# First token block of a decoder layer: own buffers for four tiles, weights on a second queue, constants turned behind unit 1

## The diff under test

The four tiles of step 0 get buffers of their own (the two of xin, and the two halves of v), sums and roots of their own, and two banks each (turned_first). The position weights are loaded into xres, not v. The gain and weight units 0 and 1 are loaded from ScalarE's queue. TensorE enters step 0 right after the four tiles are turned, waits for each tile's halves within unit 0, and runs the products of units 0 to 3 tile by tile (t outside, kk inside). The constants are turned behind unit 1 into banks 4, 5 and 7; VectorE copies them behind unit 3's split, and TensorE waits for the copies at unit 4 and for the mask at unit 7. The first load into xres for w_out waits until the position weights are turned.

```diff
@@ -177,6 +177,8 @@
         xres = sb("xres", [P, D])
         ssx = sb("ssx", [P, 2])
         rx = sb("rx", [P, 2])
+        ssx_first, rx_first = sb("ssx_first", [P, ST]), sb("rx_first", [P, ST])
+        x_first = [xin[:, 0], xin[:, 1]] + [v[:, a:a + 2].rearrange("p a n -> p (a n)") for a in (0, 2)]
         ssv = sb("ssv", [P, ST, HEADS])
         rv = sb("rv", [P, ST, HEADS])
         ssy = sb("ssy", [P, 2 * ST])
@@ -194,6 +196,7 @@
         pool_passed, sp_passed = sem("pool_passed"), sem("sp_passed")
         const_in, pool_const, halo_zero = sem("const_in"), sem("pool_const"), sem("halo_zero")
         x_in = [sem(f"x_in{b}") for b in range(2)]
+        x_first_in = [sem(f"x_first_in{t}") for t in range(ST)]
         x_sq, x_ms, x_r, x_scaled = sem("x_sq"), sem("x_ms"), sem("x_r"), sem("x_scaled")
         xT_ps, hT_hi_done, hT_lo_done = sem("xT_ps"), sem("hT_hi_done"), sem("hT_lo_done")
         v_gelu, v_sq, v_ss, v_ms, v_r, v_done = [sem(n) for n in (
@@ -227,6 +230,9 @@
 
         def is_first(i):
             return isinstance(i, int) and i == 0
+
+        def turned_first(t):
+            return bank[:, 2 * t:2 * t + 2, :].rearrange("p b (k n) -> p (b k) n", n=P)
 
 
         @block.sync
@@ -257,6 +263,8 @@
                     if is_first(i) and 0 <= k < KD:
                         if k:
                             sp.wait_ge(wo_lo_done, k)
+                        else:
+                            sp.wait_ge(ws_turned, 1)
                         sp.dma_start(xres[:], w_out[0, k * P:(k + 1) * P, :]).then_inc(wo_in, 16)
                 if is_first(i):
                     sp.wait_ge(wo_lo_done, KD)
@@ -274,15 +282,12 @@
                     sp.dma_start(x1[bass.ds(row, P), :], xres[:]).then_inc(x1_out, 16)
                     wait_apart(sp, sp_passed, (x1_out, done))
 
-            load_x(0, 0)
-            load_x(0, 1)
-            sp.dma_start(gain[:], ins["g_mix"].broadcast_to((P, D))).then_inc(gain_in, 16)
-            load_x(0, 2)
-            load_x(0, 3)
-            sp.dma_start(v[:, 0:2, :].rearrange("p a (h s) -> p (a h) s", s=CHUNK),
+            for t in range(ST):
+                sp.dma_start(x_first[t], x[0, t * P:(t + 1) * P, :]).then_inc(x_first_in[t], 16)
+            sp.dma_start(xres[:].rearrange("p (h s) -> p h s", s=CHUNK),
                          ins["w_s"][0].rearrange("h t s -> t h s")).then_inc(ws_in, 16)
-            load_unit(0, 0)
-            load_unit(0, 1)
+            sp.sem_inc(x_in[0], 16 * ST // 2)
+            sp.sem_inc(x_in[1], 16 * ST // 2)
             for name in COLS:
                 n = ins[name].shape[1] // P if name != "conv_w" else CONV_K * CONV // P
                 src = ins[name].rearrange("a (k p) -> (a k) p", p=P) if name != "conv_w" else \
@@ -350,7 +355,7 @@
             pool.sem_inc(yb_done, 1)
             pool.sem_inc(x_r, 2)
             for t in range(ST):
-                norm_x(0, t)
+                inverse_root(ssx_first[:, t:t + 1], rx_first[:, t:t + 1], D, x_sq, x_ms, x_r, t + 1, 1)
 
             pool.wait_ge(ws_copied, 1)
             pool.affine_select(out=wsT[:], in_=wsT[:], compare_op=ALU.is_ge, fill=0.0, base=0,
@@ -445,12 +450,17 @@
             act.sem_inc(c_done, 1)
             act.sem_inc(u_done, 1)
             act.sem_inc(hT_hi_done, 1)
+            act.dma_start(gain[:], ins["g_mix"].broadcast_to((P, D))).then_inc(gain_in, 16)
+            for u in range(2):
+                act.dma_start(as_unit(w_raw, u), unit_source(u)).then_inc(raw_in[u], 16)
             for t in range(ST):
-                square_x(0, 0, t)
-                if t >= 1:
-                    turn_x(0, t - 1)
-            turn_x(0, 3)
+                act.wait_ge(x_first_in[t], 16)
+                act.wait_ge(x_sq, t + 1)
+                act.activation(square[:], x_first[t], ACT.Square, accum_out=ssx_first[:, t:t + 1]).then_inc(x_sq, 1)
             split_unit(0, 0, 0)
+            for t in range(ST):
+                act.wait_ge(xT_ps, t + 3)
+                act.activation(hT_hi[:, :, t * P:(t + 1) * P], turned_first(t), ACT.Copy).then_inc(hT_hi_done, 1)
             split_unit(0, 0, 1)
             steps(act, step)
 
@@ -465,8 +475,6 @@
 
             def scale_x(tiles, t):
                 dve.wait_ge(x_r, tiles + (t + 3))
-                if t == 0:
-                    dve.wait_ge(gain_in, 16)
                 dve.scalar_tensor_tensor(xin[:, t % 2], xin[:, t % 2], rx[:, t % 2:t % 2 + 1], gain[:],
                                          ALU.mult, ALU.mult).then_inc(x_scaled, 1)
 
@@ -492,6 +500,11 @@
                     g, which = divmod(u - 4, 4)
                     if u + 2 < UNITS:
                         split_unit(units, u + 2)
+                    if is_first(i) and u == 1:
+                        dve.wait_ge(ws_turned, 1)
+                        dve.tensor_copy(wsT[:], bank[:, 4:6].rearrange("p b (h n) -> p (b h) n", n=CHUNK)).then_inc(ws_copied, 1)
+                        dve.wait_ge(gains_turned, 1)
+                        dve.tensor_copy(keep.cols[:, 0:GAIN_ROWS], bank[:, 7, 0:GAIN_ROWS]).then_inc(gains_kept, 1)
                     k = u - FIRST_WO
                     if is_first(i) and 0 <= k < KD:
                         gain_col = col("g_out_conv", k) if k < 4 else col("g_out_gmlp", k - 4)
@@ -591,16 +604,16 @@
             dve.sem_inc(hT_lo_done, 1)
             dve.sem_inc(o_done, 3)
             dve.sem_inc(x_scaled, 2)
+            dve.wait_ge(gain_in, 16)
             for t in range(ST):
-                scale_x(0, t)
-                if t >= 1:
-                    turn_x(0, t - 1)
-            turn_x(0, 3)
-            dve.wait_ge(ws_turned, 1)
-            dve.tensor_copy(wsT[:], bank[:, 0:2].rearrange("p b (h n) -> p (b h) n", n=CHUNK)).then_inc(ws_copied, 1)
-            dve.wait_ge(gains_turned, 1)
-            dve.tensor_copy(keep.cols[:, 0:GAIN_ROWS], bank[:, 7, 0:GAIN_ROWS]).then_inc(gains_kept, 1)
+                dve.wait_ge(x_r, t + 3)
+                dve.scalar_tensor_tensor(x_first[t], x_first[t], rx_first[:, t:t + 1], gain[:],
+                                         ALU.mult, ALU.mult).then_inc(x_scaled, 1)
             split_unit(0, 0)
+            for t in range(ST):
+                dve.wait_ge(hT_hi_done, t + 2)
+                cols = slice(t * P, (t + 1) * P)
+                dve.tensor_tensor(hT_lo[:, :, cols], turned_first(t), f32(hT_hi[:, :, cols]), ALU.subtract).then_inc(hT_lo_done, 1)
             split_unit(0, 1)
             steps(dve, step)
 
@@ -616,6 +629,16 @@
                                       xin[:, t % 2, k * P:(k + 1) * P], keep.ident[:])
                 mm.then_inc(xT_ps, 1)
 
+            def turn_constants():
+
+                pe.wait_ge(ws_in, 16)
+                for h in range(HEADS):
+                    mm = pe.transpose(bank[:, 4 + h // 4, (h % 4) * P:(h % 4 + 1) * P], xres[:, h * CHUNK:(h + 1) * CHUNK],
+                                      keep.ident[:])
+                mm.then_inc(ws_turned, 1)
+                pe.wait_ge(rows_in, 16 * len(COLS))
+                pe.transpose(bank[:, 7, 0:GAIN_ROWS], rows[:], keep.ident[0:GAIN_ROWS, 0:GAIN_ROWS]).then_inc(gains_turned, 1)
+
             def step(i, last):
                 units = snap(pe, i * UNITS)
                 groups = snap(pe, i * 4)
@@ -623,23 +646,34 @@
                 tiles = snap(pe, i * ST)
                 tiles_next = snap(pe, i * ST + ST)
                 pe.wait_ge(o_done, ys + 1)
-                pe.wait_ge(hT_hi_done, tiles + (ST + 1))
-                pe.wait_ge(hT_lo_done, tiles + (ST + 1))
+                if not is_first(i):
+                    pe.wait_ge(hT_hi_done, tiles + (ST + 1))
+                    pe.wait_ge(hT_lo_done, tiles + (ST + 1))
                 for u in range(UNITS):
                     pe.wait_ge(hi_done, units + (u + 3))
                     pe.wait_ge(lo_done, units + (u + 3))
                     g, which = divmod(u - 4, 4)
                     hi, lo = as_unit(w_hi, u), as_unit(w_lo, u)
                     if u < 4:
-                        for kk in range(2):
-                            for t in range(ST):
+                        for t in range(ST):
+                            if is_first(i) and u == 0:
+                                pe.wait_ge(hT_hi_done, t + 2)
+                                pe.wait_ge(hT_lo_done, t + 2)
+                            for kk in range(2):
                                 k, cols = 2 * u + kk, slice(t * P, (t + 1) * P)
                                 mm = product(pe, bank[:, t], hT_hi[:, k, cols], hT_lo[:, k, cols],
                                              hi[:, kk], lo[:, kk], k == 0, k == KD - 1)
                         mm.then_inc(unit_used, 1)
+                        if is_first(i) and u == 1:
+                            turn_constants()
                         continue
                     if u == 4:
                         pe.wait_ge(o_done, ys + 3)
+                    if is_first(i) and u == 4:
```

(19 more changed lines are left out.)

## The program it belongs to

```python
def hybrid_mixer(h, w_in, conv_w, g_v, w_s, b_s, g_out_conv, g_out_gmlp, w_out):   # h = rmsnorm(x, g_mix)
    proj = h @ w_in                                       # 1024 -> 2560
    gate_b, gate_c, xc, u, v = jnp.split(proj, [512, 1024, 1536, 2048], axis=-1)
    y_a = gate_b * causal_conv3(gate_c * xc, conv_w)
    u, v = jax.nn.gelu(u), jax.nn.gelu(v)                 # v: 8 heads of 64, each normed with g_v
    s = jnp.einsum('hts,bcshd->bcthd', jnp.tril(w_s), v) + b_s    # chunks of 128 tokens
    y_b = u * s
    return jnp.concatenate([rmsnorm(y_a, g_out_conv), rmsnorm(y_b, g_out_gmlp)], -1) @ w_out
```

## Baseline

| | |
|---|---|
| time, median of 3 runs | 2203.09 us (2202.17 to 2204.16) |
| time of the profiled execution | 2201.98 us |
| its span in the trace | 2200.3 us |
| TensorE (PE) busy | 2013.3 us, 91% |
| VectorE (DVE) busy | 1190.8 us, 54% |
| ScalarE (ACT) busy | 949.0 us, 43% |
| GpSimd (POOL) busy | 368.9 us, 17% |
| mean granted clock of TensorE | 0.958 |

### Profiler output for the unedited kernel

How to read it: one execution, slowest core, us unless ns; L and a number is a source line. 1 busy time by engine, 2 the same in 40 slices (tenths; PEclk the granted TensorE clock), 3 DMA queues, 4 the chain that set the end, 5 groups by cost and what they waited for, 6 DMA issues and landing times. The chain is left out here.

```text
span 2200.3 us, 33384 instructions
## 1 busy us (share of the span) xinstructions
PE 2013.3 (91%) x9949; PEld 1672.8 (76%) x9950; DVE 1190.8 (54%) x1541; ACT 949.0 (43%) x1256; POOL 368.9 (17%) x483
## 2 busy tenths in 40 slices
PE   6999999999996988999999739999999999999970
PEld 4788888888885977888888627888888888888860
DVE  3653543543533642455444436869766686785733
ACT  2431321322311542332332226768666676775733
POOL 1230220220210000111111111212212121221212
PEclk9999999999997989999999859999999999999985
DMA  3514323313313532222222158899979799998838
GB/s 124 187 58 143 106 68 135 114 61 133 96 58 134 166 122 78 77 77 76 76 86 84 60 222 277 303 333 342 390 261 326 247 344 341 305 344 279 255 71 322
DMA packets 183016, 400.51 MB, mean 182 GB/s; under 512 B 15452, under 2 KB 94852, under 8 KB 182948
## 3 DMA queue, kind: packets, MB, share of 16 engines
q1 hardware_dynamic: 166468, 343.36, 43.3%
q0 software_dynamic: 14176, 47.85, 8.6%
q10 hardware_dynamic: 2304, 8.39, 0.9%
HBM read 340.79 MB, written 58.75 MB: 182 GB/s over the span
## 5 line engine op out<-in xcount | busy, mean ns | idle before, releaser
L2044 DVE TENSOR_TENSOR moe_w_lo<-moe_raw,moe_w_hi 128x1024 fp32r<-128x1024 f32 x396 | 469.3, 1221 | 93.8 <-ACT moe_w_hi L1970 92.7
L1970 ACT ACTIVATE moe_w_hi<-moe_raw 128x1024 fp32r<-128x1024 f32 x396 | 410.2, 1061 | 138.5 <-PE moe_ps L107 135.8
L365 ACT ACTIVATE w_hi<-w_raw 128x1024 fp32r<-128x1024 f32 x80 | 84.7, 1060 | 313.2 <-PE mix_ps L107 228.5
L105 PE MATMUL moe_ps<-moe_w_hi,moe_xT_hi_A 128*128 128x512 f32 x528 | 212.8, 403 | 3.5 <-DVE moe_xT_lo_B L2062 2.5
L106 PE MATMUL moe_ps<-moe_w_lo,moe_xT_hi_A 128*128 128x512 f32 x528 | 209.8, 397 | 0.0
L107 PE MATMUL moe_ps<-moe_w_hi,moe_xT_lo_A 128*128 128x512 f32 x528 | 209.7, 397 | 0.0
L105 PE MATMUL mix_ps<-hT_hi,w_hi 128*128 128x512 f32 x512 | 200.6, 392 | 1.0 <-issue 1.0
L464 DVE TENSOR_TENSOR w_lo<-w_raw,w_hi 128x1024 fp32r<-128x1024 f32 x80 | 99.4, 1244 | 186.8 <-ACT w_hi L365 186.8
L106 PE MATMUL mix_ps<-hT_lo,w_hi 128*128 128x512 f32 x512 | 199.3, 389 | 0.0
L107 PE MATMUL mix_ps<-hT_hi,w_lo 128*128 128x512 f32 x512 | 199.2, 389 | 0.0
L105 PEld LDWEIGHTS moe_ps<-moe_w_hi,moe_xT_hi_A 128*128 128x128 f32 x528 | 100.4, 190 | 26.2 <-issue 4.1
(11 more groups left out here) (325 smaller groups left out, 4256.8 us busy)
## 6 DMA issues: line engine op xcount, KB each, us to landing
moe_raw<-in_w_gate_dram SPq DMA_DIRECT2D x132, 512.0 KB, 7.1
moe_raw<-in_w_up_dram SPq DMA_DIRECT2D x132, 512.0 KB, 7.8
moe_raw<-in_w_down_dram SPq DMA_DIRECT2D x132, 512.0 KB, 5.9
w_raw<-in_w_in_dram SPq DMA_DIRECT2D x80, 512.0 KB, 3.8
xin<-in_x_dram SPq DMA_DIRECT2D x16, 512.0 KB, 4.3
xres<-in_x_dram SPq DMA_DIRECT2D x16, 512.0 KB, 3.4
x<-xres SPq DMA_DIRECT2D x16, 512.0 KB, 2.7
xa<-x SPq DMA_DIRECT2D x16, 512.0 KB, 3.8
```

Of the source, the lines that this page charges most:

```text
L105: pe.matmul(out, ahi, bhi, start=first, stop=False)
L365: act.activation(out, w_raw[:, u % 2], ACT.Copy).then_inc(hi_done, 1)
L1970: act.activation(w_hi[:, u], raw[:, b], ACT.Copy).then_inc(hi_done, 1)
L2044: dve.tensor_tensor(w_lo[:, u], raw[:, b], f32(w_hi[:, u]), ALU.subtract).then_inc(lo_done, 1)
```

## Measured

| | before | after |
|---|---|---|
| time, median (same chip, 4 runs each) | 2202.63 us (2200.38 to 2204.16) | 2186.51 us (2185.85 to 2188.34) |
| span of the profiled execution | 2200.3 us | 2186.5 us |
| TensorE busy | 2013.3 us | 2012.0 us |
| mean granted clock | 0.958 | 0.959 |

The account below looks back on a forecast made before the run. The prediction took the first token block to be bound by a chain through shared tile buffers and banks, ending in the position weights. Unit 0 ending 13.3 us earlier, less 2.2 us for constants, gave 11.1 us: 2192 us, range 2187.5 to 2197.

Parts of the forecast that it names:

- What bounds the start: First token block: shared tile buffers and banks, then position weights, hold up TensorE; each microsecond saved at unit 0 reaches the end.
- The start of unit 0: TensorE's first product at about 18.5 us instead of 31.60 us, with the fourth tile loaded at 12.5 us.
- The length of unit 0: Unit 0 takes 7.6 to 8 us as before, first products at half rate, ending near 26.3 us, some 13.3 us earlier.
- The price of the constants: Between units 1 and 2 on TensorE: position-weight transposes 1.91 us plus gains 0.3 us, 2.2 us off the gain.
- Crowded queues: Seven loads crowd the two queues, the fourth tile lands late and TensorE stalls: about 2205 us, held for unlikely.

## Review

### Why the prediction was right in its path and too small in its size

The cause of the measured gain is the start of the mixer. Products are TensorE's float32r matmuls of 512 columns, and unit 0 is the first 512 KB of weights with its 24 products. TensorE's first product ran at 17.90 us instead of 31.60 us (13.70 us), unit 0 took 5.76 us instead of 8.00 us (2.24 us), and the constants (position weights and gains), now turned behind unit 1, put 1.30 us back. That makes 14.64 us at unit 4, which comes behind all that the change moves. The spans of the two traced executions differ by 13.8 us, the medians by 16.1 us (interval 12 to 19 us). Later stages give nothing more that the traces show: the difference stays between 13.7 and 14.6 us. What the medians have beyond it is within their interval and is not explained.

- **What bounds the start.** The prediction said that the tiles' shared buffers and banks, and then the constants, hold up TensorE, and that what is saved there reaches the end. This was right. The parts work only together. With the constants alone moved the kernel before gained 1.22 us at unit 4 (ratio 1.0006, interval 0.9996 to 1.0016). With everything but the constants' move it gained 4.05 us (ratio 0.9981, 0.9971 to 0.9990). The whole gained 14.64 us. Each part alone uncovers the other as the next wait. In the second of these kernels the constants share banks with the tiles and wait for all four, which makes them dearer than they would be with banks of their own; that was not tried. Starting on the first tile instead of waiting for all four is 5.40 us of the whole: with that wait put back the first product ran at 21.36 us and unit 0 took 7.71 us. What the banks of their own are worth alone was not tried.
- **The start of unit 0.** Forecast 18.5 us from loads at 1.3 to 1.7 us each, measured 17.90 us. With tiles 2 and 3 loaded into two shared buffers again the start is 22.73 us, so own buffers are worth 4.83 us of it. This step held; 0.6 us came from a fourth tile that was there by 11.96 us, not 12.5 us.
- **The length of unit 0: the step that failed.** The prediction took "7.6 to 8 us as before (its first products come at half rate)", 7.8 us in its sum. It took 5.76 us. Before, TensorE stood idle for 3.89 us ahead of unit 0, with waits of 2.5 to 3.6 us between the tiles' transposes, and its products stood 0.43 us apart for some 4.4 us. After, the last 24 transposes ran from 11.51 to 17.51 us nearly without a gap, unit 0 followed 0.39 us later, and all but its first product stood 0.23 us from the next. Two kernels, one traced execution each, show that the idle time made the difference. With a wait for all four tiles and 4.73 us of idle time, unit 0 took 7.71 us, at a granted clock of 0.50 for its first nine products; with the same wait, but 14 transposes in it, it took 5.76 us at 1.00. This term alone, 2.0 us, moves the forecast from 2192 us to 2190 us. The prediction also read a granted clock of 1.00 throughout the first stage; in the kernel before it reads 1.00 over the slow products of unit 0 too.
- **How safe the fast start is.** In the trace after the change the last eight transposes were still slow until 17.51 us, and the products from 17.90 us on were fast. With a kernel that is the same up to there, but waits for all tiles, the last eight were fast from 15.53 us on. So the rise can come at different moments, and whether every execution starts unit 0 fast is not shown; one was traced.
- **The price of the constants.** Forecast 2.2 us, from transposes that took 1.91 us before. Behind unit 1 TensorE is at its higher level, the eight took 1.03 us, and the whole addition is 1.30 us: 0.9 us too much. It is the same error as that of unit 0: durations were taken from a slow stretch and used in a fast one.
- **Crowded queues.** The fear that seven loads at once would delay the fourth tile did not come true. The second queue cost a little instead of helping: with one queue the first product ran at 17.21 us, 0.69 us earlier than with two, in one trace each.

The three differences, 0.6 us in the start, 2.0 us in unit 0 and 0.9 us in the constants, are 3.5 us; the forecast of 11.1 us plus these is 14.6 us, as measured at unit 4 (14.64). They put the forecast time at 2188.5 us, and the traced execution took 2188.34 us. That is still above the lower end of the range, 2187.5 us: three errors of the same direction used most of the 4.5 us that the range left on this side. The median of 2186.51 us lies 2 us lower. 0.5 us of that is the median of the kernel before, 2202.63 us beside the runs after and 2203.09 us when the forecast was made; no trace shows where the rest comes from.

The Trainium skill, "TensorE: Matmul & The Clock Gate", section Part 4: PE-mode transpose, states that the full rate does not engage for transposes, which do not count as busy in the same way. By that rule unit 0 would have begun slowly, as forecast, at about 2 us more. The traces here disagree: the float32 transposes themselves ran at either rate (8 in 1.94 us or in 1.09 us, the latter in the kernel with a single queue, before any product), and 14 of them kept unit 0 fast. The measurement decides.

### What to carry to other kernels

Take a matmul's duration from a stretch at the rate at which it will run: a change that closes idle gaps also speeds up what follows them, and here that was 2.2 us of 14.6 us. Where a wait names one releaser, look for the chain that ends right behind it; moving the named one alone brought 1.2 us, moving both 14.6 us. A second issuing queue did not bring the tiles sooner here; order the loads by when they are needed.

### What the runs showed of the hardware

- The granted clock read 1.00 in stretches where products of 512 columns started 0.23 us apart (2.4 GHz), and also where they started 0.43 us apart (1.2 GHz), if TensorE had not run fast before: from 31.6 to 36.0 us in the kernel before, and from 22.7 to 26.3 us in the one with two load buffers. Where it had run fast and then stood idle, it read 0.50 over the slow products: from 21.4 to 25.3 us in the kernel that waits for all four tiles, and from 26.9 to 32.9 us in the one with the constants ahead. At the start of a program the spacing has to be read.
- Float32 transposes can run at TensorE's higher rate without a product before them: 16 took 3.97 us after the change, all slow, but 3.10 us in the two that wait for all four tiles and are the same up to there, and 8 took 1.09 us in the one with a single queue. In the last of these the higher rate was there at 12.55 us; after the change the transposes were still slow at 17 us.
- The mask over 128x1024 on GpSimd took 2.12 us while VectorE split a weight unit, and 1.10 us while it did not. In the kernel with the constants ahead VectorE's split, with two operands in SBUF, ran from 24.52 to 25.74 us and the mask, begun at 24.57 us, ended at 26.69 us, 0.95 us behind the split. The Trainium skill, "SBUF — State Buffer", section SBUF: two separate sides, says that the ports that the two engines share are an exclusive lock for a whole instruction, also for a VectorE operation with two inputs in SBUF against one of GpSimd that reads SBUF. The lengths nearly agree: 0.95 us were left behind the split, and the mask takes 1.10 us alone. In the kernel before, where VectorE split units 0 and 1 beside it, the mask that TensorE waited for took 2.12 us too.
